# A layer with gathered experts on one core: cells, ranking and mixers placed anew among the gathered pairs, the latents' C loaded apart

## The chip, the cores and the metric

One core of a Trainium2 chip runs the whole layer. The metric is the device time of one execution in microseconds (us). Before: median 3743.84 us of 3 runs (3740.32 to 3746.13).

## What is computed

One layer for 128 context tokens (tile 0) and 1024 latent tokens (tiles 1 to 8), 128 tokens a tile, width 1024, f32. Latents start each mLSTM direction from a cached state; the context starts from zero and its final state is an output.

```python
h = modulate(rmsnorm(x, n1), sh1, sc1)
mq, mk, mv, mo, gt, aq, ak, av = split_cols(h @ w_in)
# mLSTM, 4 heads of 128, both directions:
num = s @ v + w_inter * (q @ C)
den = max(|sum(s) + w_inter * (q . n)|, exp(-m))
C_new = decay * C + sum(g * k v^T)
# attention: 8 heads, 2 kv heads, window 128, cached keys, sinks
x = x + g1 * (concat([m_out, a_out]) @ w_out)
h2 = modulate(rmsnorm(x, n2), sh2, sc2)
# PEER: 8 heads, product keys of 128 x 128, the 16 best experts of each
a = gelu(einsum('pd,phkd->phk', h2, u_tab[eidx]))
x = x + g2 * einsum('phk,phkd->pd', gates * a, v_tab[eidx])
```

## The kernel before, in words

`mix_and_experts` (line 654) follows the input projection. For each of 9 tiles it fetches 128 expert rows per token, u and v together, in `PAIRS` = 64 pairs of gathers; a gather brings 128 rows of 8 KB (1 MB) into one of 8 buffers `fx_ring`, so that four pairs are in flight or waiting. Per pair: POOL issues the gathers of the pair four ahead (`fetch`, line 1160) when PE is done with the buffers; DVE multiplies each row with the token's h2 and sums (line 1946); ACT takes the gelu (line 1626) and scales a selection matrix `wsel` (line 1630); PE multiplies it with the v half into `fx_acc` (line 1471).

Everything else is woven between the pairs. Each engine has its own generators, and `drive` (line 736) steps them in one order on all engines, with each engine in order within its own stream:

- *cells* (`mlstm`): 18 units u, tile and direction alternating, three steps each, 57 in all. Step 1: gate columns, exponentials, on DVE the finish of the unit before (`finish`, line 1864). Step 2: the products q C (line 1436) and k q (line 1440). Step 3: the update and the weighted values (lines 1449, 1456). 25 steps are done before the pairs begin. C is kept in `ml_c`: zero for the context units 0 and 1, after which SP stores it and loads the latents' C into the same place (lines 1086 to 1089). h goes through DRAM (`store_h`, `load_h`).
- *mixer substeps* (`mixer(t)`): 15 per tile, attention, norm, the product with w_out, the residual.
- *ranking steps* (`route(t)`): 51 per tile. Steps 6 to 13 and 20 to 27 multiply h2 with the 16 chunks of w_q (line 1341); the first half of the experts is chosen in steps 17 to 33 and the second in 34 to 50. POOL's gathers of a tile wait for step 33 of its own ranking (`s_route`), and those of the second 32 pairs for step 50. In tiles 0 to 2 w_q is streamed in chunks of 512 KB (line 1036) through few buffers, two of them for tiles 1 and 2; later it is resident, loaded in tile 2 from pair `WQ_AT` on, when all mixers are done.

`due(t, r)` says whether a mixer substep follows pair r of tile t, `pace(t, r)` how many ranking steps follow, `cells_in_pair(r)` how many cell steps. Before, in tile 0: pairs 0 to 16 have a ranking step and a cell step, pairs 17 to 24 two cell steps, pairs 25 to 39 a mixer substep; from pair 40 on one or two ranking steps of tile 1 and every second pair a substep, with two ranking steps left behind pair 63. In tile 1 four pairs of five have a substep, in tile 2 pairs 0 to 40.

## Time and profile before

| | |
|---|---|
| median of 3 runs | 3743.84 us |
| the profiled execution, its span | 3733.24 us, 3731.5 us |
| PE, DVE, POOL, ACT busy | 72%, 66%, 39%, 27% of the span |
| bytes moved | 1369 MB, 367 GB/s over the span |

The span runs from the first to the last instruction of one profiled execution, and all rows are of that one. Engines: PE multiplies matrices, PEld loads its weights, DVE is the vector engine, ACT the scalar engine, POOL GpSimd, SP issues transfers; a "q" behind the name is the engine's sequencer. A row of the timeline ends, in brackets, with the engine's idle time before it and what released it. In rows of windows a busy time stands with its number of records.

### The profile page before, as it was taken

To read this page: it belongs to the slowest core of one execution; us is meant where nothing else is said; L and a number is where in the kernel's file an instruction comes from. 1 tells how busy PE (TensorE), PEld (TensorE's weight loads), DVE (VectorE), ACT (ScalarE), POOL (GpSimd) and SP (SyncE) were. 2 spreads that over 40 slices of the span, in tenths; PEclk is the share of its full clock that TensorE was granted. 3 is DMA by queue.
4 is the path that set the end of the run, shared out by engine and by line. 5 is a ranking of instruction groups with operands and counts; after the bars stand their busy time and mean duration, and the time that the engine had idled before them with its cause. 6 is when DMAs were issued, how large, how long until landed. Compare 5 with 4: busy or idle time off the path is not lost.

```text
span 3731.5 us, 30884 instructions
## 1 busy us (share of the span) xinstructions
PE 2683.4 (72%) x9682; PEld 1041.3 (28%) x9682; DVE 2458.7 (66%) x5516; ACT 1003.4 (27%) x2707; POOL 1444.8 (39%) x1300
## 2 busy tenths in 40 slices
PE   7999885667878878867567657657656765765555
PEld 3455553333333434323112112112211211221111
DVE  3665447755776768656768676775867668586655
ACT  1232323343343344332122122212212121221111
POOL 0110114444344454443344444444444444444443
PEclk9999897879989998888688779788977977897777
DMA  7222548989899999999999999999999999999998
GB/s 295 98 98 86 189 140 335 357 349 411 343 414 406 416 377 408 370 395 412 379 427 426 426 421 427 419 425 422 414 427 418 427 416 425 423 421 427 413 427 367
DMA packets 225545, 1369.04 MB, mean 367 GB/s; under 512 B 25307, under 2 KB 36187, under 8 KB 76899
## 3 DMA queue, kind: packets, MB, share of 16 engines
q0 software_dynamic: 165888, 1208.03, 78.2%
q1 hardware_dynamic: 52000, 138.68, 10.0%
q10 hardware_dynamic: 7492, 20.36, 1.4%
q8 instruction: 76, 1.25, 0.1%
q14 instruction: 89, 0.72, 0.0%
HBM read 1337.99 MB, written 28.99 MB: 366 GB/s over the span
## 4 chain that ended last, share of the span: by engine, by line
DMA 38%; PE 21%; DVE 15%; POOL 5%; issue 5%; ACT 4%; SPq 0%; ACTq 0%; POOLq 0%; DVEq 0%
DMA fx_ring<-arg_uv,fx_eidx 34%; PE fx_acc L1471 12%; DVE fx_ring L1946 8%; POOL fx_ring L1160 5%; PE at_sP L1316 3%; ACT fx_weighted_pick L1630 2%; DMA rt_wq<-arg_w_q 2%; PE rt_qP L1341 1%; PE at_aP L1253 1%; DVE rt_rest L1809 1%; DVE rt_ab L1811 1%; DVE rt_rest L1807 1%; DMA rt_w_q<-arg_w_q 1%; ACT fx_gelu L1626 1%; PE at_sP L1237 1%
## 5 line engine op out<-in xcount | busy, mean ns | idle before, releaser
L1471 PE MATMUL fx_acc<-fx_ring,fx_weighted_pick 128*64 128x512 f32 x4608 | 1464.6, 769 | 874.9 <-ACT fx_weighted_pick L1630 846.1
L1160 POOL DMA_INDIRECT fx_ring<-arg_uv,fx_eidx x1152 | 1303.5, 1131 | 1804.1 <-PE fx_acc L1471 1513.5
L1946 DVE CUSTOM_DVE_ANT_0 fx_ring<-fx_ring,fx_h 128x1024 f32<-128x1024 f32 x1152 | 1413.2, 1240 | 721.4 <-DMA fx_ring<-arg_uv,fx_eidx 716.9
L1471 PEld LDWEIGHTS fx_acc<-fx_ring,fx_weighted_pick 128*64 128x64 f32 x4608 | 334.0, 162 | 1859.9 <-ACT fx_weighted_pick L1630 1313.2
L1626 ACT ACTIVATE fx_gelu<-fx_dot 128x2 f32<-128x2 f32 x576 | 117.2, 203 | 2041.4 <-DVE fx_dot L1946 2038.3
L424 PE MATMUL in_z<-w_in,in_hT 128*128 128x512 f32 (+1 forms) x864 | 352.0, 565 | 7.0 <-PEq L97 7.0
L1630 ACT ACTIVATE fx_weighted_pick<-fx_weighted_pick,fx_gelu 128x64 f32<-128x64 f32 x1152 | 338.3, 340 | 54.3 <-ACT fx_gelu L1626 0.7
L1341 PE MATMUL rt_qP<-rt_w_q,rt_h2T 128*128 128x512 f32 x384 | 193.6, 629 | 26.9 <-DMA rt_w_q<-arg_w_q 26.9
L424 PEld LDWEIGHTS in_z<-w_in,in_hT 128*128 128x128 f32 x864 | 163.6, 192 | 176.6 <-issue 171.3
L384 POOL COPY in_turned<-in_heads 128x320 f32<-128x320 f32 x9 | 9.1, 1010 | 320.4 <-DVE in_heads L579 320.4
L1316 PE MATMUL at_sP<-at_w_out,at_mixT 128*128 128x512 f32 x256 | 123.3, 626 | 0.0
L1341 PEld LDWEIGHTS rt_qP<-rt_w_q,rt_h2T 128*128 128x128 f32 x384 | 67.1, 194 | 155.2 <-issue 127.4
L1938 DVE TENSOR_TENSOR fx_weighted_pick<-fx_pick,fx_gates 128x512 f32<-128x512 f32 x144 | 101.0, 701 | 1.6
L1649 DVE CUSTOM_DVE_ANT_0 at_s<-at_sP,at_mask,at_sink_negated 128x512 f32<-128x512 f32 x64 | 47.0, 750 | 76.2 <-PE at_sP L1237 72.5
L1946 DVE DVE_READ_ACCUMULATOR2_ANT fx_dot<- 128x1 f32 x1152 | 94.9, 82 | 0.0
L1626 ACT ACT_TABLE_LOAD x71 | 91.1, 1283 | 1.3
L1341 PE MATMUL rt_qP<-rt_wq,rt_h2T 128*128 128x512 f32 x128 | 66.6, 646 | 22.2 <-DMA rt_wq<-arg_w_q 22.2
L631 DVE SCALAR_TENSOR_TENSOR in_ada_acc<-in_ada_w,silu,in_ada_acc 128x1024 f32<-128x1024 f32 x56 | 70.1, 1293 | 0.3
L1316 PEld LDWEIGHTS at_sP<-at_w_out,at_mixT 128*128 128x128 f32 x256 | 48.5, 200 | 75.7 <-issue 75.7
L1503 ACT ACTIVATE at_s<-at_s,at_negmax 128x512 f32<-128x512 f32 x64 | 45.9, 718 | 54.4 <-DVE at_negmax L1649 54.0
L1237 PE MATMUL at_sP<-att_kT,at_qT 64*128 64x384 f32 x128 | 58.4, 540 | 0.0
L1253 PE MATMUL at_aP<-att_v,at_pT 128*128 128x64 f32 x384 | 57.5, 289 | 0.0
(324 smaller groups left out, 2436.7 us busy)
## 6 DMA issues: line engine op xcount, KB each, us to landing
rt_wq<-arg_w_q SPq DMA_DIRECT2D x40, 512.0 KB, 7.8
fx_ring<-arg_uv,fx_eidx POOLq DMA_INDIRECT x1152, 12.4
in_ada_w<-arg_w_ada SPq DMA_DIRECT2D x32, 512.0 KB, 4.3
ml_qkT<-qkT_scratch SPq DMA_DIRECT2D x18, 512.0 KB, 6.3
ada_w<-arg_w_ada SPq DMA_DIRECT2D x8, 1024.0 KB, 13.4
w_in<-arg_w_in SPq DMA_DIRECT2D x16, 512.0 KB, 16.9
at_w_out<-arg_w_out SPq DMA_DIRECT2D x16, 512.0 KB, 13.0
rt_w_q<-arg_w_q SPq DMA_DIRECT2D x16, 512.0 KB, 25.7
```

What stands on the lines that cost most here:

```text
L424: mm = pe.matmul(zp[b % 3][:, 0:n], hT[par][:, k, :], g.w_in[:, k, c0:c0 + n], start=(k == 0), stop=(k == KD - 1))
L631: dve.scalar_tensor_tensor(ada_acc[cnd][:], ada_w[m % AW][:], g.silu[:, k, cnd:cnd + 1], ada_b[:] if k == 0 else ada_acc[cnd][:], ALU.mult ...
L1160: pool.indirect_dma_start(out=ring[j][:], out_offset=None, in_=io.uv, in_offset=bass.IndirectOffsetOnAxis(ap=eidx[t % 2][:, i:i + 1], axis=0),
L1237: pe.matmul(m.ST[h % 2][:, P:4 * P], lhs, g.akT[half, t * P:t * P + 3 * P], start=True, stop=True).then_inc(s_sc, 1)
L1253: mm = pe.matmul(aP[:, h * ADH:(h + 1) * ADH], m.pT[h % 2][:, j * P:(j + 1) * P], rhs, start=(j == 0), stop=(j == 3))
L1316: mm = pe.matmul(m.ST[half][:], m.mixT[:, j, :], m.w_out[:, j, half * 512:(half + 1) * 512], start=(j == 0), stop=(j == KD - 1))
L1341: mm = pe.matmul(banks[half][b][:], hq2T[:, k, :], w[:, b * 512:(b + 1) * 512], start=(k == 0), stop=(k == KD - 1))
L1471: mm = pe.matmul(acc[b][cg * TOKS:(cg + 1) * TOKS, :], wsel[:, i % (2 * FILL), :], ring[i % GROUP][:, D + b * 512:D + (b + 1) * 512], star ...
L1626: act.activation(gelu[:, sl], dot[:, sl], ACT.Gelu_apprx_tanh).then_inc(s_gelu, 1)
L1630: last = act.activation(wsel[:, i, :], wsel[:, i, :], ACT.Copy, scale=gelu[:, i:i + 1])
L1938: dve.tensor_tensor(wsel[:, lo:lo + FILL, :], pick[:].unsqueeze(1).to_broadcast([P, FILL, TOKS]), gates[t % 2][:, r * NC:r * NC + FILL].un ...
L1946: dve.tensor_tensor_reduce(out=ring[j][:, 0:D], in0=ring[j][:, 0:D], in1=h2r[t % 2][cg][:], scale=1.0, scalar=0.0, op0=ALU.mult, op1=ALU.a ...
```

## The change

- `drive` steps ACT's cells of pair r ahead of pair r+1 (`behind=1`) instead of behind the ranking steps of pair r.
- Cells take 27 pairs: two steps in pairs 12, 15, 18, 21 and 24, one in the others. Ranking steps 34 to 50 of tile 0 take two of three pairs up to pair 24. Mixer substeps begin at pair 27 and follow every second pair from 42; from pair 42 to 57 two ranking steps of tile 1 follow each pair, then one up to pair 59.
- In tile 1 every pair has a substep; in tile 2 pairs 0 to 29 have one, and from there on one ranking step a pair; `WQ_AT` is 30.
- The latents' C is loaded at the start into `c0`, parts of two buffers that are used later; SP no longer waits for the landing of the stores of C. Units 0 and 1 leave out the products with the zero C and the clearing.
- h of units 0 and 1 is not stored and loaded; POOL adds it from `ml_h`. The gate tile (`at_sigmoid`) of tile 0 is loaded ahead of the weights.
- The negated sink is made later on DVE.

```diff
     HQ = NSIDE // 2
-    WQ_AT = 41
+    WQ_AT = 30
...
     ROOM = 17640
-    CELL_PAIRS = 25
+    CELL_PAIRS = 27
...
         if t == 0:
-            return r >= CELL_PAIRS and (r < CELL_PAIRS + SUBS or r % 2 == 1)
-        if t == STREAMED - 1:
-            return r < WQ_AT
-        return r % 5 != 4
+            return r >= CELL_PAIRS and (r < CELL_PAIRS + SUBS or r % 2 == 0)
+        return r < WQ_AT if t == STREAMED - 1 else True
...
         if t == 0:
-            return int(r < 17) if r < CELL_PAIRS + SUBS else 1 + int(r % 3 == 0)
+            if r < CELL_PAIRS:
+                return int(r % 3 != 2 and r < 25)
+            return 0 if r < CELL_PAIRS + SUBS else 1 + int(r < 58)
         if t == STREAMED - 1:
-            return int(r < 17) if r < WQ_AT - 1 else 1 + r % 2
+            return int(r < 17) if r < WQ_AT - 1 else 1
...
     def cells_in_pair(r):
-        return 1 if r < 17 else 2
-
-    def drive(begin, pair, mixer, route, mlstm):
+        return 2 if r >= CELL_PAIRS - 15 and r % 3 == CELL_PAIRS % 3 else 1
+
+    def drive(begin, pair, mixer, route, mlstm, behind=0):
...
             for r in range(PAIRS):
+                if behind and t == 0 and 0 < r <= CELL_PAIRS:
+                    for _ in range(cells_in_pair(r - 1)):
+                        next(cells, None)
...
                     left -= 1
-                if t == 0 and r < CELL_PAIRS:
+                if not behind and t == 0 and r < CELL_PAIRS:
...
                         next(cells, None)
-                if t == 0 and r == CELL_PAIRS - 1:
-                    for _ in cells:
-                        pass
...
         srest = flat[:, 0:4 * P].rearrange("p (h k) -> p h k", h=4)
+        early = [flat, wsel[:].rearrange("p s t -> p (s t)")]
+        c0 = [x[:, 0:MH * C1].rearrange("p (h n) -> p h n", h=MH) for x in early]
...
                     m = first if t == 0 else later
-                    if t < 2:
+                    if t == 1:
                         for d in range(2):
-                            sp.wait_ge(s_hst[d], 16 if t == 0 else 16 * TILES)
+                            sp.wait_ge(s_hst[d], 16 * (TILES - 1))
...
                         sp.wait_ge(s_mT, t)
-                    sp.dma_start(m.hs, g.h_dram[0, t]).then_inc(s_hl, 16)
-                    sp.dma_start(m.hq[:], g.h_dram[1, t]).then_inc(s_hl, 16)
+                        sp.dma_start(m.hs, g.h_dram[0, t]).then_inc(s_hl, 16)
+                        sp.dma_start(m.hq[:], g.h_dram[1, t]).then_inc(s_hl, 16)
...
                     for k in range(SUBS):
-                        if k == (3 if t == 0 else 0):
+                        if k == 0 and t:
...
                             end = P - 1 if d == 0 else 0
+                            sp.wait_ge(s_so[d], 16)
...
                             sp.dma_start(io.new_m[d], g.mx[32 * d:32 * d + MH, end:end + 1]).then_inc(s_so[d], 16)
-                            sp.wait_ge(s_so[d], 32)
-                            sp.dma_start(cs[d][:], io.c0[d]).then_inc(s_so[d], 16)
...
                 load_cell(1)
+                for d in range(2):
+                    sp.dma_start(c0[d], io.c0[d]).then_inc(s_so[d], 16)
...
                 sp.dma_start(first.x1[:], io.x[0]).then_inc(s_x, 16)
+                load_h(0)
...
                 store_y(TILES - 1)
+                for d in range(2):
+                    sp.wait_ge(s_so[d], 48)
...
                         if k == 4:
-                            pool.wait_ge(s_hl, t * 32 + 32)
-                            c.link(pool.tensor_tensor(m.hs, m.hs, m.hq[:], ALU.add))
+                            if t:
+                                pool.wait_ge(s_hl, t * 32)
+                                c.link(pool.tensor_tensor(m.hs, m.hs, m.hq[:], ALU.add))
+                            else:
+                                pool.wait_ge(s_hd, 2)
+                                c.link(pool.tensor_tensor(m.hs, hd[0][:], hd[1][:], ALU.add))
...
                     d = u % 2
-                    if u >= 2:
-                        pool.wait_ge(s_hst[d], 16 * (u // 2))
+                    if u >= 4:
+                        pool.wait_ge(s_hst[d], 16 * (u // 2 - 1))
...
                         pool.memset(v1[d][:, :, P:C1], 1.0)
-                        pool.memset(cs[d][:], 0.0)
...
                         if t == 1:
-                            pe.wait_ge(s_so[d], 48)
+                            pe.wait_ge(s_so[d], 16)
...
                                 h = 2 * p + j
-                                mm = pe.matmul(R[p][:, j, 0:C1], qkT[d][:, h, :], cs[d][:, h, :], start=True, stop=True)
-                            mm.then_inc(s_i, 1)
+                                if t:
+                                    mm = pe.matmul(R[p][:, j, 0:C1], qkT[d][:, h, :], (c0[d] if t == 1 else cs[d])[:, h, :],
+                                                   start=True, stop=True)
+                            if t:
+                                mm.then_inc(s_i, 1)
...
                         for p in range(2):
-                            if p:
-                                pe.wait_ge(s_t, u * 2 + 2)
+                            if p and t:
+                                pe.wait_ge(s_t, u * 2 - 2)
...
                                 pe.wait_ge(s_sT, u + 1)
-                                pe.wait_ge(s_t, u * 2 + 1)
+                                if t:
+                                    pe.wait_ge(s_t, u * 2 - 3)
...
                     t, d = divmod(u, 2)
+                    if u < 2:
+                        return
...
                         yield
-                        for p in range(2):
-                            act.wait_ge(s_i, u * 2 + (p + 1))
+                        for p in range(2 if u >= 2 else 0):
+                            act.wait_ge(s_i, u * 2 - 3 + p)
...
-                drive(begin, pair, mixer, route, mlstm)
+                drive(begin, pair, mixer, route, mlstm, behind=1)
...
                         if t == 0 and k == 1:
+                            dve.wait_ge(s_small, 32)
+                            ca.link(dve.tensor_scalar(nsink[:], sink[:], -1.0, None, ALU.mult))
...
                     dve.wait_ge(s_cols, u + 1)
+                    if u in (2, 3):
+                        dve.wait_ge(s_so[d], 48)
+                    held_c = c0[d] if u in (2, 3) else cs[d]
...
                             h = 2 * p + j
-                            dve.scalar_tensor_tensor(cs[d][:, h, :], cs[d][:, h, :], kept(u, h),
-                                                     R[2 - p][:, j, 0:C1], ALU.mult, ALU.add).then_inc(s_cn, 1)
-                        dve.wait_ge(s_t, u * 2 + (p + 1))
+                            if u < 2:
+                                dve.tensor_copy(cs[d][:, h, :], R[2 - p][:, j, 0:C1]).then_inc(s_cn, 1)
+                            else:
+                                dve.scalar_tensor_tensor(cs[d][:, h, :], held_c[:, h, :], kept(u, h),
+                                                         R[2 - p][:, j, 0:C1], ALU.mult, ALU.add).then_inc(s_cn, 1)
...
                         nv = num[d][:, 2 * p:2 * p + 2, :]
-                        dve.tensor_tensor(nv, nv, (R[0], oE)[p][:, :, 0:C1], ALU.add).then_inc(s_n, 1)
+                        if u < 2:
+                            dve.tensor_copy(nv, (R[0], oE)[p][:, :, 0:C1]).then_inc(s_n, 1)
+                        else:
+                            dve.wait_ge(s_t, u * 2 - 3 + p)
+                            dve.tensor_tensor(nv, nv, (R[0], oE)[p][:, :, 0:C1], ALU.add).then_inc(s_n, 1)
...
                 dve.wait_ge(s_const, 2)
-                dve.wait_ge(s_small, 32)
-                dve.tensor_scalar(nsink[:], sink[:], -1.0, None, ALU.mult).then_inc(s_const, 1)
-                dve.wait_ge(s_const, 3)
...
                 add_x1(TILES - 1)
```

## Rows read from the trace of the kernel before

**Rows 1.** The page: the gathers' queue, packets, MB, share of the 16 DMA engines.

```profile
q0 software_dynamic: 165888, 1208.03, 78.2%
```

**Rows 2.** Windows, tiles 0 to 3: length; PE, PEld, DVE, ACT, POOL busy; clock; DMA; GB/s.

```profile
594.00:1031.00 437.00, 313.23 (x1417) 151.35 (x1417) 285.35 (x673) 163.04 (x409) 181.85 (x172) 0.87 0.93 369
1031.00:1411.00 380.00, 315.32 (x1250) 138.10 (x1252) 267.63 (x615) 146.34 (x343) 170.73 (x142) 0.89 1.00 406
1411.00:1792.00 381.00, 298.97 (x1168) 126.06 (x1164) 259.89 (x598) 132.17 (x320) 161.97 (x138) 0.86 0.96 385
1792.10:2113.60 321.50, 211.86 (x692) 59.59 (x692) 228.01 (x520) 69.26 (x222) 138.96 (x130) 0.79 1.01 427
```

**Rows 3.** The same view, three stretches of tile 0.

```profile
697.50:772.20 74.70, 50.13 (x262) 30.12 (x260) 40.65 (x96) 28.09 (x76) 29.67 (x34) 0.84 0.79 292
...
953.70:994.80 41.10, 31.57 (x188) 16.36 (x184) 31.69 (x99) 15.32 (x35) 15.99 (x14) 0.96 0.91 361
994.80:1031.40 36.60, 28.69 (x108) 11.64 (x104) 28.52 (x73) 9.62 (x22) 9.28 (x9) 0.97 0.71 273
```

**Rows 4.** The same: tile 1 from pairs 0, 17, 34, 51; tile 2.

```profile
1031.40:1132.20 100.80, 75.43 (x288) 31.78 (x288) 86.26 (x221) 39.82 (x91) 49.37 (x40) 0.80 1.01 421
1132.20:1230.50 98.30, 87.55 (x350) 39.39 (x350) 56.90 (x106) 45.30 (x102) 41.94 (x38) 0.95 1.00 408
1230.50:1340.40 109.90, 93.62 (x414) 42.53 (x410) 82.75 (x217) 40.08 (x92) 45.00 (x38) 0.94 0.97 392
1340.40:1411.50 71.10, 59.23 (x204) 24.63 (x206) 42.17 (x76) 21.59 (x60) 34.01 (x28) 0.83 1.00 401
1411.50:1514.30 102.80, 89.94 (x344) 41.95 (x341) 88.62 (x227) 43.26 (x98) 47.20 (x42) 0.83 0.98 394
1514.30:1577.60 63.30, 53.82 (x200) 22.05 (x198) 38.71 (x69) 23.82 (x57) 29.99 (x23) 0.87 0.95 369
1577.60:1650.50 72.90, 60.94 (x256) 27.46 (x256) 41.91 (x77) 29.98 (x70) 35.06 (x29) 0.93 0.99 395
1650.50:1717.80 67.30, 34.90 (x112) 11.17 (x108) 26.98 (x49) 13.46 (x37) 20.60 (x18) 0.77 1.01 402
1717.80:1792.10 74.30, 58.97 (x264) 23.18 (x260) 63.17 (x176) 21.20 (x59) 29.16 (x27) 0.90 0.88 362
```

**Rows 5.** Timeline, start and length in us: PE's unit 2; POOL's keys and h.

```profile
461.98 1.20 PE L1436 MATMUL at_sP<-ml_c,ml_qkT 128*128 128x129 f32 x4 [5.14 <-DMA ml_c<-arg_c]
...
458.61 1.04 POOL L1194 TENSOR_TENSOR ml_k<-ml_k,ml_cols 128x512 f32<-128x512 f32 x1 [12.23 <-DMA ml_v<-kv_scratch]
...
471.24 1.26 POOL L1139 TENSOR_TENSOR at_mix<-at_mix,at_h_square 128x512 f32<-128x512 f32 x1 [0.42 <-DMA at_h_square<-h_scratch]
```

**Rows 6.** Windows of line 1946 (four records a pair): pairs 0 to 16, then 18, 19, 20.

```profile
594.00:704.60 110.60, 42.94 (x68) 0.83 1.00 395
709.20:724.00 14.80, 2.35 (x4) 0.77 0.92 354
724.00:736.80 12.80, 3.18 (x4) 0.73 0.74 279
736.80:741.30 4.50, 2.36 (x4) 1.00 0.99 356
```

**Rows 7.** Waits of the cells' stretch (us, times, longest); line 1946, tile 0 from pair 42.

```profile
PE at_sP L1236 <- DMA at_qT<-aqT_scratch: 14.4, 1, 14.4
...
877.40:986.70 109.30, 41.97 (x70) 0.95 0.97 396
```

**Rows 8.** Timeline of POOL: the first gathers of tile 1 and of tile 3.

```profile
1025.59 0.94 POOL L1160 DMA_INDIRECT fx_ring<-arg_uv,fx_eidx  x1 [23.36 <-DVE fx_gates L1830]
...
1786.21 1.30 POOL L1160 DMA_INDIRECT fx_ring<-arg_uv,fx_eidx  x1 [15.07 <-DVE fx_gates L1830]
```

**Rows 9.** Chunks of w_q, tile 0: waits of PE and PEld (us, times); issue to landing.

```profile
  DMA rt_wq<-arg_w_q: 40.7, 20
...
DMA to landing us min/median/max: 5.0/7.9/10.7
```

## The prediction, made before the changed kernel ran

> **What bounds the kernel now.** The page first: one queue, the gathers of expert rows, carries 1208 MB [rows 1]. The windows by tile of the pair loop then say where it is the bound: tile 3 takes 321.5 us for 64 pairs with DMA full at 427 GB/s, 5.02 us a pair, and the five tiles behind it repeat it. The three tiles that also carry cells, ranking and mixers take 437, 380 and 381 us [rows 2]: 234 us above three plain tiles. Much of that is other bytes, which the change does not lessen. What it can win there is time in which DMA stands still; full is a share of 1.01. Split by stage [rows 3], it stands still in tile 0 for 16 us while two cell steps go into a pair (74.7 us at 0.79), and 15 us in the last stretch (41.1 us at 0.91 and 36.6 at 0.71). In tiles 1 and 2 [rows 4] (tile 2's rows start at pairs 0, 17, 29, 41 and 51), 1 - share/1.01 summed over nine windows gives about 24 us, 10 of them in the last one. So some 55 us at most in the pair loop, and what the prologue saves besides.
>
> **ACT's cell steps at the next pair's head: nothing.** `drive` gives ACT, for pair r, the pair, the ranking steps, the cells and then the mixer substep; now the cells of r come ahead of pair r+1. While cells last, no mixer substep is due. So the order of ACT's instructions is the old one, and no other engine gets the new argument. Price 0, not hidden but identical.
>
> **Prologue: -2 us.** Cell 2 (the first latent cell) started on PE at 461.98, 5.14 us late, released by C's load, which SP had queued behind the landing of two stores [rows 5]. C now comes early, into other buffers. Next late is the cell's own load: POOL, which waits for the same semaphore, starts at 458.61. That load is queued behind the weights, and 0.79 MB (two C of 264 KB, one gate tile) now goes ahead of it, 1.9 us at 427 GB/s; 0.26 MB less stored gives 0.6 back. The start moves to 459.9, 2.1 earlier. Tile 0's h taken from POOL's own buffers removes a wait of 0.42 us only [rows 5], since POOL does cell 3's keys just ahead of it, and these move with cell 2. The eight products with a zero C, the clearing of C and DVE's early wait for the sink lie ahead of that load and end in the same wait. Three DMA issues move forward on SP; behind them the loads already wait for bandwidth. The waits that replace the old ones (C landed, both stores landed before C is overwritten) ask for transfers issued before 462, needed after 466. Bounds: 3.4 (461.98 less 458.61) and 0, if C's bytes cost more than reckoned.
>
> **Cells over 27 pairs instead of 25: +4 us.** Up to pair 16 each pair has a cell step and a ranking step: 110.6 us for 17 pairs, 6.5 each. Doubled pairs differ by which steps meet: 14.8 us where a cell's last step meets the next one's first, 12.8 for second and third, 4.5 for first and second [rows 6]. In the first two kinds DVE waits for PE, which waits for DVE's products of the same pair. By the new formula pairs 12, 15, 18, 21 and 24 are doubled: 2 x 12.8 + 2 x 14.8 + 4.5 = 59.7. Of the 21 other pairs up to 25, 20 at 6.5 give 130 and the last, with little left in it, 5: 195. Eight of them lose their ranking step; a pair falls towards 5.0 then, so I take 1 us each, giving 187. Before, pair 24 began where the first window of [rows 3] ends, 178 us after the loop began (594.0); pairs 24 and 25, whose gathered rows had landed, needed little beyond the 2.4 us of DVE that a pair takes [rows 6]: 183 to the same pair. Hence +4. DVE's ranking steps in doubled pairs lie in its wait for PE and cost nothing; without that wait each would cost the 1 us taken above. The ends: -10 (most of the 16 us of standstill gone) and +12 (no pair falls under 6.5, and the doubled ones grow). Behind the last cell the first mixer waits 14.4 us on PE for its queries [rows 7], with the same distance from the last store as before: no change.
>
> **Tile 0 from pair 42: -7 us.** Before, tile 1's ranking ran to pair 63 and two steps beyond, and POOL stood 23.36 us before the first gather of tile 1 until DVE had its gates [rows 8]. Now step 33 falls on pair 59, before POOL needs it at pair 60. That takes away the 15 us of [rows 3]. But pairs 42 to 57 get two ranking steps each. 17.5 pairs with 25 such steps took 109.3 us [rows 7], 6.2 each. Sixteen of the steps multiply by a weight chunk of 512 KB, of which two fit; a chunk lands 7.9 us after issue, 5.0 at best [rows 9]. Two in one pair are a turn of that loop plus about 2 us of products: 7 to 10 us a pair, eight such pairs 56 to 80. With ten others at 6.2 to 7 that is 118 to 150 us for 18 pairs, where 117 stood (877.4 to 994.7 in the windows). Four gathered pairs, 20 us, can lie ready and make good part of it, but only once. So +1 to +29 less the 15 and less a few us of catching up. I take a net -7, nearer the low end, because a chunk lands sooner when the gathers beside it stand still. Ends -15 and +14.
>
> Against this stands a figure of the Trainium skill, "DMA: Bandwidth & Descriptors", section "Anatomy of one DMA": 2.0 us plus bytes over 436 GB/s, there for transfers issued by GpSimd. By it a chunk would land in an estimated 3.2 us, two steps would fit in a pair, the term would be -15 and the sum -19 instead of -11. The trace disagrees, with 7.9 us beside the gathers.
>
> **Denser mixers: -6 us.** In tile 1 all 64 pairs get a substep, where 52 had one. Tile 2 shows the pace of full pairs: with ranking 102.8 us for 17, against 100.8 in tile 1, +2 [rows 4]. Without, pairs 17 to 40 of tile 2 took 136.2 us, 5.68 each, 0.66 above a plain pair, and 21 to 24 more such pairs elsewhere in tile 1: eight added substeps at 0.66 make 5, and pairs 51 to 63 go from 71.1 to 74, +3. Tile 1: +10; 0 if transfers cover it, 17 if tile 2's slowest row (72.9 us for 12 pairs) is the measure. In tile 2 the first 29 pairs stay, 102.8 + 63.3. One pair takes 6; ten go with the resident w_q load as before, 67.3; 24 plain pairs at 5.02 make 121, and step 33 still falls on pair 62, so a shorter stall stays: POOL stood 15.07 us there [rows 8]; I leave 5 for it. Sum 366 against 380.6: -15, rounded, and with the substep that tile 0 passes on -16. Together -6, ends -16 and +8. The w_q load's SP waits (last x1 stored) come 11 pairs earlier, just behind the last substep, as before.
>
> **Sum.** -2 + 4 - 7 - 6 = -11. The profiled execution took 3733.24 us (span 3731.5), below the three runs with their median of 3743.84. A shift in microseconds carries over: 3733.
>
> **The rivals.** *Slower:* PE, in order, stands at tile 1's chunks in pairs 45 to 48 and 52 to 55, and the gathers' ring of four pairs fills. It decides once such pairs pass 8.5 us: eight make 68, with ten others 130 and more, and the 13 us over the old 117 eat the gain. For it speaks a chunk's 7.9 us; against it the 5.0. That term is then +14: -2 + 4 + 14 - 6 = +10, 3754 us. *No change:* tile 1 is bound by its engines and loses 17 instead of 10; -4, 3740. For it: DMA at 0.97 in one of its windows; against it: 1.00 and 1.01 in the others. *Chunks at their best:* they land in 5.0 us, eight pairs take 7 each and nothing is left of the price; -2 + 4 - 15 - 6 = -19, 3725. For it: the shortest of [rows 9]; against it: their median. It is also what the page's figure would do. *More:* transfers cover the spread cells and the doubled steps: -2 - 10 - 15 - 6 = -33, 3711. For it: DMA already full in pairs 0 to 16; against it: the 14.8 us pairs that stay. *The change does not do what it says:* true of ACT's part, and counted in all of them.
>
> **The numbers.** The forecast has 0.40 (own range 3722 to 3740), chunks at their best 0.10, more 0.10, no change 0.21, slower 0.19. A measurement of this kernel tells about 0.2%, 7.5 us. Of the forecast 0.30 falls below 3736.4 and 0.10 above; with *chunks* and *more* that is 0.50 faster, with *no change* 0.31 the same, and 0.19 slower. The range goes from 3710, just past *more*, to 3757, past *slower*; it takes in the ends of the single terms, which will not all fall on one side.
>
> **What would show it.** Right: the POOL wait at tile 1's first gather gone, tile 0 near 434 us; tile 1 near 390, tile 2 near 365; PE's cell 2 at 460; ACT's order unchanged. Wrong: PE and its weight loads idle at the w_q chunks well over the old 40.7 us [rows 9], doubled pairs above 15 us, or tile 1 unchanged.

## The result, and the profile of the changed kernel

The changed kernel took 3709.33 us (median of 4 runs, 3705.61 to 3710.74), the kernel before 3742.08 in the runs beside it (3737.51 to 3746.13): a ratio of 0.9911, 95% interval 0.9894 to 0.9928. That is 33 us faster, three times the 11 that were forecast, and just below the low end of the range. The profiled execution took 3710.48 us (span 3708.7), against 3733.24 before.

The page first: the gathers carry what they carried in [rows 1].

```profile
q0 software_dynamic: 165888, 1208.03, 78.4%
```

The windows of tiles 0 to 3 answer to [rows 2]; the columns are the same (length; PE, PEld, DVE, ACT, POOL busy; granted clock, DMA share, GB/s).

```profile
595.30:1039.70 444.40, 313.49 (x1405) 152.24 (x1405) 282.27 (x674) 166.06 (x412) 190.52 (x173) 0.85 0.92 362
1039.70:1414.70 375.00, 333.84 (x1400) 153.23 (x1396) 274.60 (x636) 165.38 (x370) 177.14 (x144) 0.94 1.01 415
1414.70:1770.40 355.70, 264.84 (x1032) 103.95 (x1032) 249.35 (x576) 117.08 (x296) 161.85 (x134) 0.89 0.99 409
1770.40:2092.10 321.70, 212.01 (x690) 59.88 (x692) 227.90 (x519) 69.31 (x222) 146.13 (x130) 0.79 1.01 426
```

Tile 0 is 7 us longer than in [rows 2], tile 1 is 5 us shorter, tile 2 is 25 us shorter, tile 3 is unchanged. The stages inside tiles 0 to 2, in the same view of the changed kernel: pairs 0 to 26, 42 to 59 and 60 to 63 of tile 0; pairs 34 to 50 of tile 1; pairs 0 to 16, 29 to 40, 41 to 50 and 51 to 63 of tile 2.

```profile
595.30:777.80 182.50, 121.68 (x607) 66.89 (x607) 132.31 (x334) 73.34 (x198) 85.10 (x88) 0.84 0.94 366
876.80:1013.30 136.50, 99.68 (x422) 44.77 (x419) 83.47 (x225) 48.23 (x106) 42.81 (x35) 0.87 0.88 341
1013.30:1039.70 26.40, 19.55 (x82) 8.65 (x83) 13.29 (x23) 7.84 (x23) 16.81 (x14) 0.91 0.80 303
1242.00:1343.50 101.50, 92.55 (x444) 45.08 (x440) 85.43 (x226) 46.46 (x102) 47.78 (x39) 0.98 1.01 424
1414.70:1509.80 95.10, 77.71 (x310) 33.99 (x312) 86.18 (x227) 41.98 (x93) 46.14 (x38) 0.89 1.01 414
1573.40:1651.10 77.70, 47.34 (x139) 14.18 (x139) 33.74 (x61) 16.51 (x49) 29.33 (x25) 0.84 1.01 411
1651.10:1701.20 50.10, 35.94 (x184) 14.48 (x182) 32.59 (x80) 11.76 (x38) 22.66 (x20) 0.95 1.01 427
1701.20:1770.40 69.20, 48.07 (x164) 15.06 (x160) 56.75 (x138) 16.11 (x48) 26.59 (x24) 0.90 0.91 383
```

Pairs 42 to 59 of tile 0 took 117.3 us before:

```profile
877.50:994.80 117.30, 89.31 (x422) 41.62 (x418) 70.78 (x176) 47.29 (x110) 44.96 (x40) 0.95 0.97 398
```

These pairs now take 19 us more, with DMA at 0.88, while pairs 60 to 63 win 10 (26.4 for the 36.6 of [rows 3]). The surprise stands in two rows that carry at least as many substeps as before: pairs 34 to 50 of tile 1 went from 109.9 to 101.5, and pairs 0 to 16 of tile 2 from 102.8 to 95.1 [rows 4]. Both now have DMA full at 1.01.

### The profile page after: what moved, and what is told of

It reads as the page before. It is cut to its first block, busy times and chain, and to the rows that moved or that the text cites. A ratio compares the mean times of both kernels' runs of the same rounds, so it can differ in the third digit from the quotient of the medians.

```text
span 3708.7 us, 30838 instructions
## 1 busy us (share of the span) xinstructions
PE 2657.9 (72%) x9666; PEld 1031.5 (28%) x9666; DVE 2451.1 (66%) x5516; ACT 1007.2 (27%) x2704; POOL 1458.3 (39%) x1298
## 4 chain that ended last, share of the span: by engine, by line
DMA 39%; PE 21%; DVE 12%; POOL 6%; issue 5%; ACT 4%; SPq 1%; ACTq 0%; POOLq 0%; DVEq 0%
DMA fx_ring<-arg_uv,fx_eidx 35%; PE fx_acc L1484 12%; DVE fx_ring L1972 7%; POOL fx_ring L1170 5%; PE at_sP L1325 3%; ACT fx_weighted_pick L1645 2%; PE rt_qP L1350 1%; DMA rt_wq<-arg_w_q 1%; PE at_aP L1262 1%; DMA rt_w_q<-arg_w_q 1%; DMA ml_v<-kv_scratch 1%; DVE rt_rest L1826 1%; DVE rt_ab L1828 1%; ACT fx_gelu L1641 1%; DVE rt_rest L1824 1%
## 5 line engine op out<-in xcount | busy, mean ns | idle before, releaser
L1484 PE MATMUL fx_acc<-fx_ring,fx_weighted_pick 128*64 128x512 f32 x4608 | 1446.9, 761 | 910.5 <-ACT fx_weighted_pick L1645 885.2
L1170 POOL DMA_INDIRECT fx_ring<-arg_uv,fx_eidx x1152 | 1318.7, 1145 | 1767.1 <-PE fx_acc L1484 1501.3
L1964 DVE TENSOR_TENSOR fx_weighted_pick<-fx_pick,fx_gates 128x512 f32<-128x512 f32 x144 | 100.3, 697 | 1.6
L1872 DVE TENSOR_TENSOR ml_e<-at_sP,ml_e 128x512 f32<-128x512 f32 x18 | 12.5, 692 | 79.5 <-POOL ml_e L1209 56.5
## 6 DMA issues: line engine op xcount, KB each, us to landing
w_in<-arg_w_in SPq DMA_DIRECT2D x16, 512.0 KB, 16.3
```

The source lines that it names most:

```text
L1170: pool.indirect_dma_start(out=ring[j][:], out_offset=None, in_=io.uv, in_offset=bass.IndirectOffsetOnAxis(ap=eidx[t % 2][:, i:i + 1], axis=0),
L1484: mm = pe.matmul(acc[b][cg * TOKS:(cg + 1) * TOKS, :], wsel[:, i % (2 * FILL), :], ring[i % GROUP][:, D + b * 512:D + (b + 1) * 512], star ...
L1964: dve.tensor_tensor(wsel[:, lo:lo + FILL, :], pick[:].unsqueeze(1).to_broadcast([P, FILL, TOKS]), gates[t % 2][:, r * NC:r * NC + FILL].un ...
```

## The experiments

Times are medians. Beside each run the kernel before ran on the same chip (its medians were 3735.3 to 3737.2), and gains are against that. A mixer's substeps are counted from 0: 1, 3, 5 and 7 hold its attention scores. The "last choosing steps" are ranking steps 34 to 50 of a tile, on its own pairs 0 to 16 in tiles 1 and 2. In the diffs "..." stands for lines left out.

**Both kernels vary.** First the changed kernel again (no edit).

> The changed kernel once more, on the same chip as the next three: 3709 us, tiles 0 to 2 at 444, 375 and 356 us in the profiled execution, give or take 3. If these lengths move by more than that between executions, the stage readings of one pair of profiles don't bear the argument.

3713.51 us, 23 us below the kernel before (ratio 0.9935, 0.9922 to 0.9949). Tiles 0 to 2 took 445.5, 375.3 and 350.3 us. So the gain is 23 to 33 us, depending on chip and runs, and a single stage can move by 5 us, more than the 3 that were expected: a stage difference of that size needs a second trace.

**One part undone at a time.** Tiles 1 and 2 back to the old schedule:

```diff
-    WQ_AT = 30
+    WQ_AT = 41
...
-        return r < WQ_AT if t == STREAMED - 1 else True
+        if t == STREAMED - 1:
+            return r < WQ_AT
+        return r % 5 != 4 or (t == 1 and r == 4)
...
-            return int(r < 17) if r < WQ_AT - 1 else 1
+            return int(r < 17) if r < WQ_AT - 1 else 1 + r % 2
```

> The changed kernel with the old mixer and ranking schedule in tiles 1 and 2 (a substep in four pairs of five in tile 1, in the first 41 pairs of tile 2, the resident w_q load at pair 41, ranking steps by 1 + r % 2 behind it). Theory A, the gain is that of the denser mixers: the two traces put 30 us of gain into tiles 1 and 2 (380.2 to 375.0 and 380.6 to 355.7), so this run stands near 3739 us, tile 2 is back near 380, and DMA stands still there some 10 us longer. Theory B, the forecast's size (6 us for this part): 3715 us, and tiles 1 and 2 keep most of the gain because it comes from what tile 0 leaves behind.

3736.1 us against 3737.2 before (0.9997, 0.9983 to 1.0011): all of the gain is gone. (The substep in pair 4 of tile 1 makes up for the one that tile 0 now leaves over.) Pairs 34 to 50 of tile 1 and pairs 0 to 16 of tile 2 are back at their old lengths or above, and so is tile 2 as a whole, the third row:

```profile
1232.20:1343.10 110.90, 94.71 (x408) 44.66 (x406) 82.57 (x219) 40.12 (x94) 41.05 (x35) 0.91 0.95 387
1411.70:1517.20 105.50, 88.38 (x342) 39.96 (x339) 89.95 (x228) 44.14 (x101) 47.88 (x42) 0.85 0.98 401
1411.70:1794.90 383.20, 298.38 (x1164) 125.94 (x1160) 260.06 (x596) 132.56 (x323) 163.47 (x139) 0.86 0.96 388
```

Tile 1 as a whole took 376.8 us, 2 more than in the changed kernel, for what its pairs 34 to 50 lost came back in pairs 0 to 16 (100.3 us instead of 105.0). By the profiles nearly all of the gain lies in tile 2.

Tile 0's old pace from pair 42:

```diff
-            return r >= CELL_PAIRS and (r < CELL_PAIRS + SUBS or r % 2 == 0)
+            return r >= CELL_PAIRS and (r < CELL_PAIRS + SUBS or r % 2 == 1)
...
-            return 0 if r < CELL_PAIRS + SUBS else 1 + int(r < 58)
+            return 0 if r < CELL_PAIRS + SUBS else 1 + int(r % 3 == 0)
```

> The changed kernel with the old pace of tile 0 from pair 42 (1 + (r % 3 == 0) ranking steps a pair, mixer substeps on odd pairs, four steps left behind pair 63). Theory A, doubled ranking steps cost more than the stall they remove: the traces show that stretch at 153.9 us before and 162.9 after, so this run stands some 9 us lower, near 3700 us, with POOL's wait for the gates before tile 1 back at over 20 us. Theory B, the forecast: the stall costs more than the doubled steps, 3716 us.

3707.2 us (gain 30, 0.9919), inside the spread of the changed kernel: neither theory. The windows of pairs 42 to 59 and 60 to 63 show why:

```profile
877.30:994.50 117.20, 91.36 (x388) 42.45 (x384) 63.69 (x159) 46.61 (x107) 43.06 (x38) 0.85 0.92 369
994.50:1041.40 46.90, 34.23 (x120) 14.71 (x120) 32.71 (x88) 9.84 (x22) 8.94 (x10) 0.87 0.65 242
```

117.2 + 46.9 is 164.1, against 136.5 + 26.4 = 162.9 in the changed kernel: the doubled steps cost what the stall before tile 1 cost.

The cells as before (one a pair to pair 16, then two), the rest new:

```diff
-                return int(r % 3 != 2 and r < 25)
+                return int(r < 17)
...
-        return 2 if r >= CELL_PAIRS - 15 and r % 3 == CELL_PAIRS % 3 else 1
+        return 1 if r < 17 else 2
```

> The changed kernel with the old order of cells and ranking in pairs 0 to 26 (one cell step and one ranking step up to pair 16, then two cell steps), the first mixer still at pair 27. Theory A, spreading gains a little: pairs 0 to 25 took 182.8 us before and 180.2 after, so 3 to 6 us slower, 3712 to 3715 us. Theory B, the forecast: spreading costs 4 us, so this run stands at 3705 us.

3716.1 us (0.9954, 0.9938 to 0.9969), 3 to 7 us above the changed kernel. So spreading probably gains a little, as theory A has it; the interval overlaps that of the changed kernel's repeat, so it is not settled. Pairs 0 to 26 took 187.1 us instead of 182.5, DMA at 0.90 instead of 0.94:

```profile
595.10:782.20 187.10, 127.80 (x605) 69.51 (x605) 132.68 (x332) 70.71 (x196) 83.32 (x88) 0.81 0.90 348
```

The new schedule alone, on the old prologue: in the kernel before, `due`, `pace` and `cells_in_pair` of the change, and

```diff
-    WQ_AT = 41
+    WQ_AT = 30
...
-    CELL_PAIRS = 25
+    CELL_PAIRS = 27
```

The new prologue alone is the reverse: the changed kernel with these three functions and two numbers of before.

> The kernel before with the new schedule alone (cells, pace, mixers, w_q load), its prologue, its loads of C and tile 0's h as before. Theory A, the prologue part costs about 1 us (the first pair began at 594.0 before and at 595.3 after): 3708 us, PE's cell 2 at 462.0 and the first pair at 594. Theory B, the forecast: the prologue part saves 2 us, 3711 us. The time alone will hardly tell them apart; the start of the first pair does.

> The changed kernel with the whole old schedule: what is left of the change is the prologue's part (C of the latents loaded apart and early, the products with a zero C left out, tile 0's h from buffers, its own store waits gone). Theory A, from the run of the schedule alone, 5 us or so above the changed kernel: this part saves some 5 us, not in the prologue (first pair at 594 or 595, as before) but in tile 0's cells and first mixer, 3733 us against 3737 on the same chip. Theory B, from the two profiles (first pair 1.3 us later): no gain, 3738 us. The forecast said 2 us saved, ahead of the first pair.

3715.0 us (0.9941, 0.9925 to 0.9957) and 3734.3 us (0.9992, 0.9979 to 1.0004). The prologue's part is worth some 2 us that the runs can't tell from nothing. The first pair began at 597.9 and 593.1 us; such starts differ by several microseconds between executions of one prologue, so two of them settle nothing (all of them stand below, under the prologue's term).

**Is it density, or which step meets which?** The mixers seven pairs later, as dense as in the changed kernel:

```diff
-    WQ_AT = 30
+    WQ_AT = 37
...
+        if t == 1:
+            return r >= 7
...
-            return int(r < 17) if r < WQ_AT - 1 else 1
+            return int(r < 17) if r < WQ_AT - 1 else 1 + int(r % 4 == 0)
```

> The changed kernel with the mixers seven pairs later against the ranking, but as dense: no substep in pairs 0 to 6 of tile 1, then one in every pair to pair 36 of tile 2, the w_q load at pair 37; the first substep of mixer 5 then falls on pair 41 of tile 1, as in the kernel before, and step 33 on pair 62 of tile 2, as in both. Theory A, it is the meeting of substeps with ranking steps (attention scores with the w_q chunks in pairs 34 to 50 of tile 1, and with the choosing steps in pairs 0 to 16 of tile 2) that costs: pairs 34 to 50 of tile 1 go back from 101 to some 110 us, and the kernel to 3720 us or more. Theory B, it is the density, the end of the mixers 11 pairs earlier and the gaps that go: most of the gain stays, some 3714 us (seven of the eleven pairs are given back in tile 2, at 0.66 us each).

3748.2 us (1.0031, 1.0020 to 1.0043): slower than the kernel before, and 35 us above the changed kernel. Pairs 34 to 50 of tile 1 took 112.1 us, as theory A has it. Its profiled execution was 7 us above the median, and not all of its loss is the edit's: tile 1 was 23 us longer than in the changed kernel and tile 2 9, but tile 0, which the edit does not touch, was 9 longer too. Two places in tile 1 show what the shift does. The timeline of SP and, below it, the transfers issued from 1222 to 1223.5 us (the last column is the time from issue to landing):

```profile
1216.99 0.33 SPq L1040 DMA_DIRECT2D rt_wq<-arg_w_q  x1
1217.36 0.46 SPq L1006 DMA_DIRECT2D at_mix<-h_scratch  x1
1217.87 0.50 SPq L1007 DMA_DIRECT2D at_h_square<-h_scratch  x1
1218.41 0.44 SPq L1008 DMA_DIRECT2D at_sigmoid<-kv_scratch  x1
1222.70 0.33 SPq L1040 DMA_DIRECT2D rt_wq<-arg_w_q  x1
```

```profile
rt_wq<-arg_w_q SPq DMA_DIRECT2D x1, 512.0 KB, 18.3
```

The chunk behind a new mixer's three loads lands after 18.3 us, not 7.7. The Trainium skill ("DMA: Bandwidth & Descriptors", "Two DMAs through the same engine are not ordered") says that within one queue of one DMA engine descriptors start in order. The landings of this trace agree: the three loads land by 1237.3 us, the chunk behind them at 1241.0. The last chunk of the tile, in pair 43, also took 18.3 us. The kernel before had the same thing there, at 1291.5 us (13.2 us, and 16.3 and 16.7 in the two other traces with its order); in the changed kernel the last chunk of that tile takes 7.7 us. Of before, then of the changed kernel:

```profile
rt_wq<-arg_w_q SPq DMA_DIRECT2D x1, 512.0 KB, 13.2
```

```profile
rt_wq<-arg_w_q SPq DMA_DIRECT2D x1, 512.0 KB, 7.7
```

The other place is a score substep (3, 5 or 7) beside or right behind the last choosing steps. The mixers-later kernel, windows of pairs 17 to 19 of tile 1, and one wait of DVE there:

```profile
1150.80:1168.90 18.10, 15.59 (x47) 7.70 (x46) 9.14 (x20) 11.42 (x23) 1.87 (x2) 0.56 0.86 344
```

```profile
1163.46 0.75 DVE L1666 CUSTOM_DVE_ANT_0 at_s<-at_sP,at_mask,at_sink_negated 128x512 f32<-128x512 f32 x1 [8.01 <-PE at_sP L1248]
```

And the kernel before: the 22 us ahead of pair 14 of tile 2, then pairs 14 and 15:

```profile
1465.00:1487.40 22.40, 16.97 (x59) 5.73 (x57) 20.21 (x58) 7.42 (x20) 8.41 (x9) 0.91 1.01 413
1487.50:1505.80 18.30, 18.30 (x57) 9.12 (x57) 13.94 (x19) 8.16 (x17) 4.72 (x4) 0.56 0.88 359
```

The granted clock falls from 0.91 to 0.56, so most of these matmuls run at the lower level (1.2 GHz). PE, busy 17.0 of 22.4 us ahead, is then busy all of 18.3. DVE needs its scores before it can take the next pair, the ring isn't refilled, and DMA falls to 0.88. The two other traces with the old order of tiles 1 and 2 (tiles 1 and 2 back, and the prologue alone) have the same in pair 14: 11.7 us at a granted clock of 0.50.

To part the two, tile 2's ranking went eight pairs later in tile 1, which puts the start of a mixer among both groups of chunks; then the same with SP's loads for a mixer moved away from the chunks.

```diff
-        return 1
+        return int(r < 17 or r >= 25) if t == 1 else 1
```

> The changed kernel with tile 2's ranking eight pairs later in tile 1 (its steps 0 to 33 on pairs 25 to 58 instead of 17 to 50); mixers, their density and tile 2 stay. The w_q chunks are then asked for in pairs 31 to 38 and 45 to 52, and in each of these stretches a mixer begins (substeps 0 to 2, which queue the loads of h and x on SP ahead of a chunk). Theory A, chunks behind those loads: two or more chunks land 13 to 18 us after issue instead of 8, PE waits for them, tile 1 takes 390 us or more instead of 375, the kernel 3725. Theory B, in the run with the mixers seven pairs later something else was dear (their later end, the later w_q load): tile 1 stays within 4 us of 375 and the kernel at 3712.

```diff
-                        if k == 0 and t:
-                            load_h(t)
+                        if k == 0 and t == 1 or k == 10 and 0 < t < TILES - 1:
+                            load_h(max(t, 1) + (k == 10))
...
-                        if k == 2 and t:
+                        if k == 5 and t:
                             sp.wait_ge(s_x1o, t * 16)
```

> As the run with the ranking eight pairs later, but SP's loads for a mixer moved away from the chunks: h and the sigmoid rows at substep 10 of the mixer before, x at substep 5 instead of 2. Theory A, those loads ahead of the chunks are what costs: no chunk over 11 us, tile 1 back within 5 us of 375. Theory C, it is PE's own work (attention scores and their turns meeting chunk products, in order) that costs: chunks land in 8 us and tile 1 still takes 385 us or more.

3736.3 us (0.9998) and 3722.5 us (0.9956, 0.9940 to 0.9972). In the first run three chunks took 14.7, 18.3 and 19.9 us. The windows of tile 1, and PE's wait for chunks in it, of the first and then of the second:

```profile
1041.90:1447.90 406.00, 347.42 (x1400) 159.14 (x1396) 274.50 (x636) 162.80 (x368) 177.05 (x144) 0.90 0.96 383
```

```profile
PE rt_qP L1350 <- DMA rt_wq<-arg_w_q: 17.0, 6, 5.5
```

```profile
1043.00:1437.30 394.30, 346.59 (x1399) 156.09 (x1394) 274.58 (x635) 162.76 (x368) 180.62 (x144) 0.91 0.99 396
```

```profile
PE rt_qP L1350 <- DMA rt_wq<-arg_w_q: 6.0, 3, 2.7
```

The shift costs 31 us of tile 1 (375.0 to 406.0). The loads are 12 of them, 14 by the medians, though no chunk took more than 11.8 us in the second run. What stays is 19 us by the profiles, 10 by the medians (12.8 gained, where the changed kernel's repeat gains 23): theory C, engine work meeting engine work, is true as well. The same instructions, only at other pairs, give away the whole gain.

For the other meeting, the mixers of tile 2 eleven pairs later:

```diff
-    WQ_AT = 30
+    WQ_AT = 41
...
-        return r < WQ_AT if t == STREAMED - 1 else True
+        return 11 <= r < WQ_AT if t == STREAMED - 1 else True
...
-            return int(r < 17) if r < WQ_AT - 1 else 1
+            return int(r < 17) if r < WQ_AT - 1 else 1 + r % 2
```

> The changed kernel with no mixer substep in pairs 0 to 10 of tile 2, then one in each to pair 40, w_q load at 41: the score substeps 3 and 5 of mixer 7 again fall on pairs 14 and 16, beside the last choosing steps, as in the kernel before. Theory A, that meeting cost the 8 to 10 us in pairs 0 to 16: although eleven substeps fewer lie in them, they take 95 us or more, with DMA standing still for 3 us or more about pair 15, DVE waiting there for PE's scores and PE's clock at its lower level. Theory B, each substep has its price (0.66 us or so): pairs 0 to 16 take 88 us. Either way tile 2 is longer, with the w_q load eleven pairs later: 370 to 380 us.

3730.4 us (0.9979). Windows of tile 2, pairs 0 to 16, 14 to 18, and 18 alone:

```profile
1413.50:1506.70 93.20, 59.36 (x212) 19.67 (x212) 80.78 (x209) 26.46 (x73) 45.30 (x38) 0.82 1.01 425
1484.00:1521.90 37.90, 31.47 (x132) 16.40 (x134) 28.48 (x53) 20.09 (x41) 14.09 (x12) 0.78 0.93 382
1508.90:1521.90 13.00, 11.90 (x36) 6.64 (x38) 4.04 (x12) 7.49 (x15) 1.87 (x2) 0.50 0.76 295
```

By pairs 0 to 16 both theories miss: 93.2 us with 6 substeps, where the changed kernel takes 95.1 with 17 (93.7 in the repeat). Pairs 14 to 16 did not stall this time; the stall came at pair 18, substep 7, outside that window, with the clock at 0.50. Pairs 14 to 18, which hold score substeps 3, 5 and 7, tell the theories apart. The kernel before, then the changed kernel, in these five pairs; last, pairs 3 to 7 of the changed kernel, where the same five substeps (3 to 7 of mixer 7) now stand:

```profile
1487.50:1526.00 38.50, 34.21 (x134) 18.20 (x136) 28.62 (x54) 20.58 (x41) 13.60 (x12) 0.70 0.87 347
1489.80:1519.70 29.90, 24.01 (x94) 10.14 (x94) 25.51 (x48) 13.91 (x29) 14.13 (x10) 0.89 1.00 403
1430.20:1460.20 30.00, 25.94 (x136) 13.85 (x132) 24.74 (x84) 20.23 (x41) 14.06 (x13) 0.94 1.01 426
```

All five traces in which mixer 7 begins on pair 11 have 37.8 to 38.5 us here, whether the stall falls on pair 14 or on pair 18; all nine with the changed kernel's order in tile 2 have 29.8 to 30.0. So theory A holds, for some 8 us, and the substeps are not dear by themselves: on pairs 3 to 7, where this run without substeps took 26.7 us, they add 3. Nor are they free: pairs 0 to 10 took 54.6 us here without a substep and 59.1 in the repeat with eleven, 0.4 each. PE has as many records in the first row as in the third, but is busy 34.2 us at a granted clock of 0.70 instead of 25.9 at 0.94: the 8 us more are about those that the pairs lose. (In this run it is 31.5 us at 0.78, 5.5 of the 8.)

**The same two in the kernel before.** First its loads moved as above and nothing else:

```diff
-                        if k == (3 if t == 0 else 0):
+                        if k == 3 and t == 0 or k == 0 and t == 1:
                             load_h(t)
+                        if k == 10 and 0 < t < TILES - 1:
+                            load_h(t + 1)
...
-                        if k == 2 and t:
+                        if k == 5 and t:
```

> The kernel before, with SP's loads for a mixer moved away from the chunks and nothing else: h and the sigmoid rows at substep 10 of the mixer before, x at substep 5 instead of 2. Theory A, in the kernel before the stall of pairs 42 to 50 of tile 1 came from the last chunk, which stood 13 to 17 us behind the loads of mixer 5: it lands in under 10 us, pairs 34 to 50 take 103 us instead of 110, the kernel is 7 us faster, 3730. Theory C, it came from score substeps meeting chunk products on PE: pairs 34 to 50 still take 108 us or more and the time is that of the kernel before, 3737.

Then six more substeps late in its tile 1, which take mixer 7 off the choosing steps of tile 2:

```diff
-        return r % 5 != 4
+        return r % 5 != 4 or t == 1 and r >= 34
```

> The kernel before with six more mixer substeps in tile 1 (one in every pair from 34 on) and the rest as it was, the w_q load at pair 41 too: mixer 7 begins on pair 5 of tile 2 instead of 11, so none of its score substeps (3, 5 and 7) falls on the last choosing steps or right behind them (pairs 14 to 18). Theory A, that meeting cost: pairs 0 to 16 of tile 2 go from 103 to 105 down to 95 us, without a standstill at pair 15, although as many substeps lie in them; the kernel takes 3724 us. Theory B, the gain of the changed kernel in these pairs came from elsewhere: they stay above 101 us, and the kernel gains only what six substeps at 0.66 us give, 3733 us.

The first: 3730.0 us (0.9980, 0.9967 to 0.9993), as theory A has it. The last chunk landed in 7.6 us, and pairs 34 to 50 of tile 1 took 104.9 us, where the three traces with the old order and the old loads have 109.7 to 110.9; its profiled execution also stalled in pairs 18 and 19 of tile 2, at a clock of 0.51:

```profile
1244.30:1349.20 104.90, 91.29 (x410) 42.59 (x408) 85.66 (x218) 39.78 (x94) 43.76 (x37) 0.95 0.97 407
1523.60:1539.40 15.80, 14.76 (x41) 7.26 (x42) 6.84 (x17) 9.96 (x20) 1.87 (x2) 0.51 0.58 219
```

The second: 3734.4 us (0.9995), undecided. Pairs 0 to 16 of tile 2 took 98.8 us, part of the way, and pairs 14 to 18 went all of it, from 38.5 us to 28.1:

```profile
1510.40:1538.50 28.10, 23.90 (x85) 9.61 (x83) 25.05 (x44) 7.19 (x18) 14.94 (x12) 0.88 0.96 383
```

But mixer 5 now began two pairs earlier, among the chunks of tile 1, and two of these took 18.2 and 14.6 us. Its tile 0, which no edit touched, took 449.2 us where the profile of before had 437.4.

**A faster version.** Two ranking steps in pairs 46, 49 and 52 of tile 2, so that step 33 falls on pair 59; then also single steps over the first eight chunks of tile 0:

```diff
-            return int(r < 17) if r < WQ_AT - 1 else 1
+            return int(r < 17) if r < WQ_AT - 1 else 1 + int(r in (46, 49, 52))
```

> The changed kernel with two ranking steps instead of one in pairs 46, 49 and 52 of tile 2, so that step 33, which gives tile 3 its first gathers, falls on pair 59 instead of 62. Theory A, POOL's wait there (DMA stands still for 6.8 us in pairs 51 to 63) is what is left to gain: 3703 us, the wait gone, pairs 51 to 63 at 63 us. Theory B, that stall is made good behind it, by the gathers that run free at full rate: 3709 us.

```diff
-            return 0 if r < CELL_PAIRS + SUBS else 1 + int(r < 58)
+            return 0 if r < CELL_PAIRS + SUBS else 1 + int(not 45 <= r < 53)
```

> The changed kernel with the three doubled steps in tile 2 (step 33 on pair 59) and, in tile 0, one ranking step a pair instead of two over the first eight chunks (pairs 45 to 52), then two in each pair, so that step 33 falls on pair 62 instead of 59. Theory A, the doubled chunk steps cost more than the later step 33: pairs 42 to 63 take 150 us instead of 162, the kernel 3697 us. Theory B, the two cancel, as they did with the old pace: 3707 us.

3708.0 us (0.9922, 0.9905 to 0.9940) and 3701.6 us (0.9904, 0.9889 to 0.9918). The first: pairs 51 to 63 of tile 2, now with DMA full. The second: pairs 42 to 59 and 60 to 63 of tile 0.

```profile
1706.40:1768.30 61.90, 42.63 (x152) 13.47 (x152) 53.77 (x123) 15.99 (x48) 29.88 (x27) 0.88 1.01 426
```

```profile
876.70:991.60 114.90, 85.58 (x387) 39.42 (x384) 69.51 (x183) 46.59 (x107) 41.34 (x36) 0.90 0.96 390
991.60:1028.10 36.50, 27.75 (x108) 12.25 (x107) 26.95 (x63) 9.60 (x22) 11.72 (x11) 0.87 0.70 254
```

That is 7 us less in tile 2 (69.2 to 61.9), as theory A of the first run has it, and 11.5 less in tile 0 (162.9 to 151.4), as theory A of the second has it, though the second profile is of the fastest of its runs. The second has the lowest median of all; it is told apart from the kernel before and from the changed kernel's repeat (0.9935), not from its first measurement (0.9911). The first run's time is told apart from neither measurement, so by the time its theories stay undecided; the second's time lies between its two, 3697 and 3707.

## Why the prediction was wrong

**Denser mixers, -6: the term that failed.** Undone, it takes away 22 us or more; by the profiles the two tiles gained 30, far outside the bounds of -16 and +8. The prediction priced a substep at 0.66 us wherever it stands, from a mean over pairs 17 to 40 of tile 2. So it charged tile 1 with 10 and left pairs 0 to 16 of tile 2 at 102.8. Tile 1 came out 5 shorter (3 by the means of all traces: 376.8 to 380.2 us in three with its old order, 372.4 to 380.0 in eight with the new one), and pairs 0 to 16 of tile 2 came out 8 shorter. What a substep costs depends on which ranking step it meets: substeps 3 to 7 of mixer 7 stand in five pairs of 30.0 us at the head of tile 2 and in five of 38.5 at its last choosing steps. Moving the mixers moved these meetings, a thing that the working never looked at. In the kernel before, mixer 5 began among the last chunks of tile 1, and mixer 7's score substeps fell on the last choosing steps of tile 2; both are gone. The second meeting was worth some 8 of the 9.5 us that pairs 0 to 18 of tile 2 gained; of the 8 us in pairs 34 to 50 of tile 1, the loads ahead of the last chunk were 5, by the run that moved these alone. The end of tile 2, from pair 29, came as worked out: 197.0 us (77.7 + 50.1 + 69.2) for 199.3.

**The budget of 55 us was too narrow too.** It counted only time in which DMA stands still, some 18 us of it in tile 2, and tile 2 gained 25. Tile 2 moved 385 GB/s at a share of 0.96 before and 409 at 0.99 after; scaled to a share of 1 that is 401 and 413. So equal shares did not move equal bytes, and by this estimate about half of tile 2's 25 us lies there.

**Tile 0 from pair 42, -7: about 0.** The doubled chunk steps cost 19 us, within the +1 to +29 of the prediction; of the 15 us stall 10 went, and the "few us of catching up" did not come. By the profiles that is +9 (153.9 to 162.9), by the run with the old pace nothing; the old pace took 153.9 to 162.1 us in the four traces with the old order of tile 0, so the +9 rests on a short one. The rival *slower* was right about this place: its condition (130 us and more for pairs 42 to 59) was met with 136.5. It failed by what the two tiles behind it won. The time lies beside the rival *more* (3711 us), but not by its mechanism: tile 0, where that rival had most of its gain, became longer.

**Cells, +4: about -3.** By the medians of the run with the old cells 3 to 7 us were gained, near the noise; by the traces 2.5 to pair 26. Up to pair 42, which also holds the first mixer, the executions of one kernel differ by more than that (281 to 290 us). The five doubled pairs came as priced, 59.7 us; the windows of the products' line, added up, give

```profile
sum 60.80, DVE 13.07; mean DVE 2.61
```

The 21 single pairs were mis-sized. Pair 26 began 180.2 us behind the first one (182.7 before), so they took 119.4 us, 5.7 each, where the prediction had 127. With a doubled pair only every third one the ring refills in between; against the run with the old cells, DMA's standstill in pairs 0 to 26 falls from about 20 us (187.1 at 0.90, where full is 1.01) to 13 (182.5 at 0.94).

**Prologue, -2: in keeping with the traces, not shown by the times.** In the two profiles PE's first latent cell started later, at 462.96 instead of the 461.98 of [rows 5], and POOL's keys, which wait for the same load, at 463.05 instead of 458.61:

```profile
462.96 1.23 PE L1446 MATMUL at_sP<-rt_rest,ml_qkT 128*128 128x129 f32 x4 [6.22 <-DMA ml_v<-kv_scratch]
```

```profile
463.05 1.04 POOL L1203 TENSOR_TENSOR ml_k<-ml_k,ml_cols 128x512 f32<-128x512 f32 x1 [16.77 <-DMA ml_v<-kv_scratch]
```

The releaser is the one that the prediction named. But the profile of before was the earliest of its kind. With the old prologue the cell started at 461.98, 464.40, 464.89 and 467.74 us in four traces, with the new one at 459.84 to 464.16 in twelve: means of 464.8 and 461.8. The first pair began at 597.4 and 594.3 us in the mean. So the start moves by some 3 us in the mean, near the forecast, though the traces are not all of one chip; the run of the prologue alone gained 2.3 us, which is within the noise.

**ACT's part, 0: right.** The run of the schedule alone has `drive` without the new argument. From the first pair to pair 33 of tile 0 ACT's 244 instructions stand there in the same order as in the changed kernel.

**A smaller fault lies in the sum.** It shifted one profiled execution, 10 us below the median. Its tile 0 was short: 437.4 us, where the same code took 449.2 in another execution. Profile against profile the gain is 22.8 us, 3721 on the prediction's scale and inside the range.

**What stays open:** why the clock falls in just these places (PE was busy 76% of the stretch ahead of the fall in the kernel before), and how the 19 us that a shift costs without its loads divide between the clock and PE's order; and what the 3 us are by which pairs 34 to 50 of tile 1 beat the kernel before with its loads moved (101.5 for 104.9).

## What to carry to other kernels

Where several schedules run side by side on in-order engines, price a shift by its meetings: write out pair by pair which steps fall together before and after, and look in the old trace for the pairs that stall. A mean price per step hides them. An edit that moves nothing but a phase (here eight pairs) cost as much as the whole change had gained, 24 us for 23. Choose the window of a reading by where the meeting stands: the one from pair 0 to 16 cut it in two. Keep bulk loads of one stream out of the pairs in which another asks for chunks on the same queue. And read several executions of the base before a sum is hung on one.

## What was not expected of the hardware

Where a mixer begins on pair 11 of a tile, its score substeps meet a granted clock of 0.50 or 0.51 at pair 14 (three traces) or pair 18 (three traces, one of them in tile 1), and pairs 14 to 18 are equally long either way. Such pairs are no fault of the old order alone: the changed kernel has one at pair 11 of tile 1 (10.8 us at 0.52) in its first trace and one at pair 52 (12.1 us at 0.50) in the repeat, both at score substeps, and neither trace has the other's. A chunk of 512 KB landed in 7.6 us or in 18.3, by what stood ahead of it on its own queue. At a share of 1.01 DMA moved 402 GB/s in pairs 41 to 50 of tile 2 before and 427 in tile 3 [rows 2, rows 4].
